# Moving a VectorE product on the x tile behind the third and fourth Toeplitz mask

### What is the reference?

```python
hn = rms_norm(h, norm_pre)                 # x * rsqrt(mean(x*x) + EPS) * gain
u_s, z_s, q, k, v, z_n = split(hn @ W_in)
y_s = s5_bidirectional(u_s, ...)           # 32 groups x 16 channels, 64 complex states, both directions
y_s = gelu(y_s); y_s = y_s * sigmoid(y_s @ w_glu + b_glu) * silu(z_s)
y_n = neighborhood_attention_2d(q, k, v, na_rpb) * silu(z_n)
h = h + rms_norm(concat(y_s, y_n) @ W_out, norm_post)
h = h + sigmoid(h @ W_pg) * rms_norm(p @ W_ple, ple_norm)
```

### What does the change do?

The two instructions of `normed` leave the place behind the angles, ahead of unit 8k+4 and of all four masks, and stand in the same even pass behind the masks of T banks 2 and 3, ahead of unit 8k+6 and of the scan.

```diff
                     if i == 3 and k + 1 < 16:
                         angles(k + 1)
-                    if i == 3 and k % 2 == 0 and k <= 14:
-                        normed(k // 2)
                 if k == 1:
                     weights("q", wq, npre8)
                     weights("n", wn, P.npre)
                 if k < 16:
                     lag0(k, 0)
                     lag0(k, 1)
                     twist(k)
                 unit(8 * k + 5)
                 if k < 16:
                     lag0(k, 2)
                     lag0(k, 3)
+                if k % 2 == 0 and k <= 14:
+                    normed(k // 2)
                 unit(8 * k + 6)
                 if k < 16:
                     scan(k)
```

### What does the profiler show before the change?

The page is one execution under the profiler, slowest core; times in us unless marked ns, Lnnn a source line. Parts: engine busy times, 40 slices in busy tenths (PEclk is TensorE's granted clock), DMA queues, the critical chain, the costliest instruction groups (busy, mean ns, idle before and its releaser), DMA issues.

```text
span 1168.2 us, 21148 instructions; the slowest of 8 cores (1149.3 to 1168.2 us)
## 1 busy us (share of the span) xinstructions
PE 992.2 (85%) x6388; PEld 494.9 (42%) x6480; DVE 869.3 (74%) x1360; ACT 641.2 (55%) x1022; POOL 178.5 (15%) x236
## 2 busy tenths in 40 slices
PE   4788957997699898898988977777768999999995
PEld 1333423444355454454644534434423444444442
DVE  0386938995787887878878636878857999999973
ACT  2336332433344554445556559999866666665642
POOL 2000000012000000000000000000002554555554
PEclk9889979998899999999999997989969999999998
DMA  9978995897824435344344396977474787677663
GB/s 128 217 144 153 170 198 124 192 212 165 157 91 118 127 102 168 110 118 115 103 138 143 81 248 233 230 214 194 93 170 110 171 181 172 165 190 187 140 158 108
DMA packets 119774, 182.22 MB, mean 156 GB/s; under 512 B 51952, under 2 KB 88816, under 8 KB 115696
## 3 DMA queue, kind: packets, MB, share of 16 engines
q1 hardware_dynamic: 111088, 136.43, 40.4%
q0 software_dynamic: 8576, 44.44, 24.4%
HBM read 153.69 MB, written 61.08 MB: 184 GB/s over the span
## 4 chain that ended last, share of the span: by engine, by line
PE 40%; DVE 29%; DMA 12%; issue 11%; ACT 5%; DVEq 1%; SPq 1%; POOL 1%; POOLq 0%; ACTq 0%
PE ps L1742 9%; PE ps L1775 9%; PE ps L968 6%; PE ps L1490 4%; DMA u_d<-sb_ust 3%; PE ps L1459 3%; DMA sb_cst<-cst 3%; PE ps L1754 2%; ACT sb_E L1433 2%; DVE sb_R L1177 2%; DVE sb_tt L1163 2%; DVE sb_ust L442 2%; PE ps L1765 2%; DVE sb_m L418 2%; DVE sb_MM L1126 2%
## 5 line engine op out<-in xcount | busy, mean ns | idle before, releaser
L407 PE MATMUL ps<-sb_x,sb_wu 128*128 128x512 bf16 x468 | 110.9, 393 | 19.1 <-DVE sb_ust L442 16.4
L1775 PE MATMUL ps<-sb_wgate,sb_h1T 128*128 128x512 bf16 x504 | 117.0, 383 | 4.9 <-ACT sb_sg L1717 4.4
L1433 ACT ACTIVATE sb_E<-ps 128x1024 bf16<-128x1024 f32 (+5 forms) x144 | 107.1, 809 | 3.5 <-PE ps L1459 3.2
L1520 DVE TENSOR_TENSOR sb_E<-sb_E,sb_x 128x1024 bf16<-128x1024 bf16 (+3 forms) x128 | 71.2, 594 | 39.8 <-ACT sb_E L1433 39.3
L1669 POOL TENSOR_TENSOR sb_et<-sb_et,sb_h 128x1024 f32<-128x1024 f32 x32 | 75.5, 2358 | 65.0 <-DVE sb_h L1805 57.1
L1459 PE MATMUL ps<-sb_Qb,sb_Kb 64*128 64x256 bf16 (+3 forms) x544 | 51.9, 264 | 38.4 <-ACT sb_E L1433 34.9
L1490 PE MATMUL ps<-sb_E,sb_Vb 128*64 128x256 bf16 (+4 forms) x1088 | 80.8, 268 | 2.1 <-DVE sb_E L1520 0.9
L407 PEld LDWEIGHTS ps<-sb_x,sb_wu 128*128 128x128 bf16 x480 | 48.1, 101 | 80.1 <-issue 27.7
L1775 PEld LDWEIGHTS ps<-sb_wgate,sb_h1T 128*128 128x128 bf16 x512 | 50.4, 99 | 66.5 <-issue 7.6
L1712 ACT ACTIVATE sb_h1b<-sb_h 128x1024 bf16<-128x1024 f32 x32 | 33.8, 1057 | 79.8 <-DVE sb_h L1805 79.8
L1742 PE MATMUL ps<-sb_wout,sb_mixn 128*128 128x512 bf16 x250 | 67.1, 387 | 9.5 <-DVE sb_h L1801 4.8
(11 more groups left out here) (201 smaller groups left out, 2025.7 us busy)
## 6 DMA issues: line engine op xcount, KB each, us to landing
sb_xo<-xo SPq DMA_DIRECT2D x32, 512.0 KB, 5.5
out<-sb_et SPq DMA_DIRECT2D x32, 512.0 KB, 5.7
sb_x<-xs POOLq DMA_DIRECT2D x15, 1024.0 KB, 14.0
sb_x<-xn POOLq DMA_DIRECT2D x9, 1024.0 KB, 12.1
u_d<-sb_ust SPq DMA_DIRECT2D x128, 64.0 KB, 8.7
sb_Ub<-u_d SPq DMA_DIRECT2D x32, 256.0 KB, 4.4
v_d<-sb_Vs SPq DMA_DIRECT2D x9, 768.0 KB, 6.7
sb_Vb<-v_d SPq DMA_DIRECT2D x9, 768.0 KB, 8.9
```

The lines of the kernel that those rows point to most:

```text
L407: ins = q.matmul(B.pair(k)[:, (ct % 2) * 512:(ct % 2) * 512 + 512], lhsT=w[:, kt, ct * 128:(ct + 1) * 128], rhs=x[:, kt, :], start=(kt == ...
L1433: B.emptied(k, q.activation(out=E[n % NE][:, 0:2 * m].rearrange("p (h m) -> p h m", h=2), in_=B.pair(k).rearrange("p (h m) -> p h m", h=2) ...
L1520: q.tensor_tensor(out=ev, in0=ev, in1=tv, op=ALU.mult).then_inc(s_prob, 1)
L1775: ins = q.matmul(B.pair(k)[:, 512 * h:512 * h + 512], lhsT=h1T[t % 2][:, kt, :], rhs=X.wgate[:, kt, 512 * h:512 * h + 512], start=(kt == 0 ...
```

### How fast was the old version?

| what | value |
|---|---|
| median of 3 runs | 1168.93 us (1167.21 to 1216.22) |
| profiled execution | 1169.75 us, span 1168.2 us (cores 1149.3 to 1168.2 us) |
| busy over the span | PE 992.2 us (85%), DVE 869.3 us (74%), ACT 641.2 us (55%) |
| 388 to 412 us | PE 19.53, DVE 19.69, ACT 11.55 us busy |
| 412 to 437 us | PE 24.46, DVE 19.87, ACT 12.62 us busy |
| `normed` (L1115) | 16 instructions, median 2284 ns, 271.2 to 635.6 us |
| PE L1053 waits for DVE L1209, 295 to 655 us | 32.5 us, 22 times, longest 7.5 us |
| first `matrices` instruction (L1126) of four passes in a row | 408.91 (in pass 5), 430.96 (pass 6), 457.40 (pass 7), 480.22 us (pass 8) |

### What was expected?

The prediction took VectorE, occupied nearly without a break in the middle stage, to bound the kernel. About 7 us lost over six or seven even passes was added to 1169 us, giving 1176 us, range 1166 to 1183 us.

### Faster or slower?

Slower: a run takes 1.1% more time than it did.

The changed kernel takes 1182.26 us (median), against 1169.06 us for the kernel before in the same rounds: a ratio of 1.0114, with a 95% interval of 1.0085 to 1.0142. It is 13 us slower. All of it lies in the middle stage. Averaged over the eight cores, the spans grow by 13.8 us (1159.2 to 1173.0 us), and the stretch from the first cosine instruction of the stage to the last one grows by 14.0 us. What follows is unchanged. A ratio and its interval go by fast executions alone, while a median is over all of them, slow ones with a lower granted clock on one die included, so a ratio is not always the quotient of two medians.

A forecast was written before the change was run, and what follows sets the result against it.

The forecast's parts named there:

- TensorE's wait is no gain if it goes: Even passes of the middle stage: TensorE's 2.59 us wait for the first mask goes, but no work leaves VectorE.
- The other wait that the forecast named: Two units into the next pass: TensorE needs the bank VectorE empties behind the scan, late by 1.1 us.
- The gap in an even pass: Ahead of the first mask: VectorE waits for ScalarE's sine tables and eviction, losing about 1.1 us more per even pass.
- Passes 0 and 14 have slack of their own and should change little: Passes 0 and 14 of the middle stage: little change expected, with no size given.
- TensorE would keep little of its gain: Start of each odd pass: the first unit reads the product, ending near 449.3 us against a start of 450.74 us before.
- the first term only: Steady even passes: six or seven of them, each 0.9 to 1.2 us longer, giving about 7 us.
- The other side: Odd passes: TensorE sets the pass length and keeps a 1.4 us earlier start, eight times, giving 1158 us; no separate chance.

### Why was the prediction right in its mechanism and left out half of the cost?

**The main cause.** VectorE sets the length of a pass here, and ahead of its first mask it waits in nearly every pass for ScalarE, which makes sine tables from the angles before it evicts the first Toeplitz bank. The product of x and its roots used to fill this wait. Behind the masks it fills nothing: the idle time ahead of the first mask went from 0.41 to 1.57 us in an even pass, and the pass grew by the same 1.16 us; in pass 14 it went from 1.46 to 5.11 us on one core. With half of the product (2.28 us) back ahead of the masks, the even passes 4 to 12 were as short as before and the kernel took 1.0007 times the time before, with an interval of 0.9987 to 1.0027, against 1.0114 for the change. With the whole product behind two masks instead of four, TensorE no longer waited for it, and the even passes were still 1.0 us longer: its lateness for TensorE is not what lengthens them. In an even pass TensorE fills the bank only 0.26 us ahead of ScalarE's eviction, so by these rows a faster ScalarE would shorten that gap by no more than this (an estimate).

**TensorE's wait is no gain if it goes.** The forecast held that 2.59 us of TensorE waiting for the mask would vanish and bring nothing, because TensorE would run into the product at the start of the next pass. It did: between 345 and 625 us on core 4, 20.3 us of waits for the mask became 3.4 us, and 24.3 us of waits for the product appeared. The other wait that the forecast named, two units later for a bank that VectorE empties behind the scan, did not come: TensorE had two such waits before (1.9 us) and none with the change.

**The gap in an even pass.** The forecast was 1.1 us, from the 2.2 us that the first mask needs behind the angles in a pass without the product. It measured 1.13 to 1.16 us in the even passes 4 to 12 and 7.1 us in the even passes 2 to 12 together, where "about 7 us" was said for six or seven passes.

**The step that failed: "Passes 0 and 14 have slack of their own and should change little".** Pass 14 grew by 4.9 us. The sign was there: in that pass the first mask already waited for ScalarE with the product of 4.49 us ahead of it (1.46 us on core 1, 0.76 us on core 4), where the even passes 2 to 12 show 0.41 us of mere hand-over. A wait that is left after the filling is not slack; it says that the gap is larger than the filling, so all 4.5 us of the product come out as time. The pass grew by another 0.4 us: on core 1 the mask now starts 0.93 us behind the start of the eviction, where it was 0.57 us, and no run shows why. ScalarE has two table loads of 1.28 us and an exponential of 0.95 us there. With the product of that pass alone put back, the pass took 27.32 us instead of 32.16 us; with the exponential and its load moved behind the first evictions it took 29.90 us. The Trainium skill, "ScalarE: Activation LUTs", section "What ACT_TABLE_LOAD costs", gives a load as about 1283 ns and a switch with its drain as 2.66 us. The trace agrees on the load (1.28 us), but in pass 14 of the changed kernel it starts 0.02 us after the activation ahead of it ends and the next activation follows 0.01 us after it, so a switch is taken here at 1.3 us.

**The term that was missing: the odd passes.** The forecast said that TensorE would keep little of its gain, but gave its new wait no price. The 3.93 us of waiting for the product ended with a granted clock at 1.2 GHz: eight matmuls took 3.57 us instead of 1.89 us. TensorE started the first unit of pass 7 1.06 us earlier than before against VectorE's angles and the third one 2.07 us later. It then reached the first Toeplitz bank late, and VectorE's gap in that odd pass was 2.71 us against 1.97 us. This is 2.5 us over the stage, all of it in passes 5 to 11. With the product behind two masks the odd passes 5 to 11 averaged 22.4 us, as before the change, instead of 23.0 us; with only one half of it late, the wait was 1.94 us, the unit behind it ran at 2.4 GHz, and they averaged 22.2 us.

**The sum.** 7.1 (even passes) + 4.9 (pass 14) + 2.5 (odd passes) - 0.5 (passes 0 and 1) = 14.0 us in the traces, 13.2 us between the medians. The forecast had the first term only: 1176 us against 1182.3 us, a growth of 7 us where 13.2 us was measured. The time lies near the top of the range of 1166 to 1183 us.

**The other side.** That TensorE's earlier start of each odd pass would stay won needed TensorE to set the pass. It started 1.06 us earlier in pass 7 and lost that again at the half clock. With the product 4 us earlier in VectorE's order, the kernel was still slower by a ratio of 1.0095 (1.0063 to 1.0127), so TensorE does not set it.

**Passes 0 and 1.** Pass 0 has the same loss: it grew by 3.7 us. The product stood ahead of a wait for TensorE's v units there, and without it this wait of VectorE is 6.8 us instead of 2.4 us, averaged over the eight cores. Here real slack lies behind it: in pass 1 VectorE's wait for the DMA store of v falls from 4.8 to 0.4 us, and the pass shrank by 4.2 us. So the forecast held for the two together. This is read from the traces alone; no run tested it.

### What carries over to other kernels?

Before an operation is moved on a busy in-order engine, look at what that engine waits for right behind it. If the wait would be there without the operation, the operation is free where it stands, and anywhere else it costs about the length of the gap or its own, whichever is shorter (here 1.16 us of a product of 4.49 us in most even passes, and all of it in pass 14); compare with a stretch that has the same waits without the operation, and look at each special pass by itself, since a wait that is left there means the gap is larger still. Where only part of an operation is needed to fill the gap, only the rest can be moved without lengthening it.

### What did the runs show of the hardware?

TensorE's clock: after a wait of 1.94 us in the kernel with the split product, the next unit ran at 2.4 GHz (1.67 us for seven matmuls), and after 3.93 us in the changed kernel at 1.2 GHz (3.57 us for eight). Between them the length of the wait alone does not decide. In the kernel with the product behind two masks, core 4 has both:

```profile
438.20 1.89 PE L968 MATMUL ps<-sb_x,sb_wk 128*128 128x512 bf16 x8 [2.68 <-DVE sb_zg L1102]
...
481.21 3.17 PE L968 MATMUL ps<-sb_x,sb_wk 128*128 128x512 bf16 x7 [2.50 <-DVE sb_zg L1102]
```

The slow unit was not new with the change either. In the kernel before, a unit of pass 6 behind the wait of 2.59 us for the first mask and one of 0.62 us for the second ran at 1.2 GHz too (core 4):

```profile
442.75 3.51 PE L968 MATMUL ps<-sb_x,sb_wn 128*128 128x512 bf16 x8
```

From 350 to 620 us on core 4 the granted clock was 0.97 before, 0.95 changed, 0.98 with the product behind two masks, and 0.99 with the split product.

ScalarE's tables: a switch took 1.28 us in pass 14 of the changed kernel, from 0.02 us behind the activation ahead of it to 0.01 us ahead of the next one, and no drain showed on either side.
